# One more narrow matmul in front of each item of an expert layer's up product

**Trace summary.** How to read it: one execution, slowest core, us unless ns; L and a number is a source line. 1 busy time by engine, 2 the same in 40 slices (tenths; PEclk the granted TensorE clock), 3 DMA queues, 4 the chain that set the end, 5 groups by cost and what they waited for, 6 DMA issues and landing times.

```text
span 2157.0 us, 35090 instructions
## 1 busy us (share of the span) xinstructions
PE 2078.4 (96%) x13569; PEld 1818.3 (84%) x13569; DVE 1369.9 (64%) x2082; ACT 996.5 (46%) x1630; POOL 278.0 (13%) x357
## 2 busy tenths in 40 slices
PE   6999999999999899996999999999999999999996
PEld 4778888888878677775999999999999999999995
DVE  3664648995994677757555655556565665656557
ACT  5923554344631545532444544445444444445455
POOL 0001000000001011020011112111221112111120
PEclk9999999999999999998999999999999999999998
DMA  7464333333327665456366665576665765667565
GB/s 258 151 246 133 107 106 99 124 114 91 120 85 235 234 205 192 150 197 245 119 219 229 234 213 195 199 248 214 203 217 184 272 201 184 217 216 249 199 235 224
DMA packets 188285, 407.95 MB, mean 189 GB/s; under 512 B 15956, under 2 KB 53396, under 8 KB 187300
## 3 DMA queue, kind: packets, MB, share of 16 engines
q1 hardware_dynamic: 162212, 318.36, 42.8%
q0 software_dynamic: 25984, 88.39, 12.6%
HBM read 329.59 MB, written 77.12 MB: 189 GB/s over the span
## 4 chain that ended last, share of the span: by engine, by line
PE 77%; DVE 11%; DMA 4%; ACT 3%; issue 3%; SPq 2%; POOL 0%; DVEq 0%; ACTq 0%; POOLq 0%
PE bh L55 11%; PE bh L57 11%; PE bh L56 11%; PE bank L55 7%; PE bank L57 7%; PE bank L56 7%; PE eby L55 5%; PE eby L57 5%; PE eby L56 5%; DVE acc L854 4%; DMA wraw<-in_w_in_dram 1%; PE ebt L2295 1%; PE bank L1037 1%; DVE over L2019 1%; PE bank L1419 1%
## 5 line engine op out<-in xcount | busy, mean ns | idle before, releaser
L55 PE MATMUL bh<-xt_hi,shi 128*128 128x256 f32 x2048 | 573.6, 280 | 2.6 <-DVE slo L2449 2.0
L57 PE MATMUL bh<-xt_hi,slo 128*128 128x256 f32 x2048 | 571.6, 279 | 0.0
L56 PE MATMUL bh<-xt_lo,shi 128*128 128x256 f32 x2048 | 571.4, 279 | 0.0
L2449 DVE TENSOR_TENSOR slo<-raw,shi 128x1024 fp32r<-128x1024 f32 x384 | 456.2, 1222 | 156.1 <-ACT shi L2357 152.0
L2357 ACT ACTIVATE shi<-raw 128x1024 fp32r<-128x1024 f32 x384 | 390.5, 1054 | 128.4 <-PE eby L57 126.6
L55 PEld LDWEIGHTS bh<-xt_hi,shi 128*128 128x128 f32 x2048 | 384.4, 188 | 3.7 <-issue 2.4
L57 PEld LDWEIGHTS bh<-xt_hi,slo 128*128 128x128 f32 x2048 | 385.0, 188 | 0.0
L56 PEld LDWEIGHTS bh<-xt_lo,shi 128*128 128x128 f32 x2048 | 383.1, 187 | 0.6
L55 PE MATMUL bank<-h_hi,whi 128*128 128x512 f32 x704 | 283.2, 402 | 0.2 <-DVE wlo L717 0.2
L56 PE MATMUL bank<-h_lo,whi 128*128 128x512 f32 x704 | 275.7, 392 | 0.0
L57 PE MATMUL bank<-h_hi,wlo 128*128 128x512 f32 x704 | 275.5, 391 | 0.0
(11 more groups left out here) (347 smaller groups left out, 3119.4 us busy)
## 6 DMA issues: line engine op xcount, KB each, us to landing
raw<-in_exp_w_dram SPq DMA_DIRECT2D x96, 2048.0 KB, 11.0
uT<-stage POOLq DMA_DIRECT2D x72, 256.0 KB, 2.7
xb<-in_ada_w_dram SPq DMA_DIRECT2D x24, 512.0 KB, 5.7
wraw<-in_w_in_dram SPq DMA_DIRECT2D x22, 512.0 KB, 5.3
adaw<-in_ada_w_dram SPq DMA_DIRECT2D x8, 1024.0 KB, 9.5
xb<-in_x_dram SPq DMA_DIRECT2D x16, 512.0 KB, 4.5
xt<-in_x_dram POOLq DMA_DIRECT2D x16, 512.0 KB, 5.4
x2d<-xt POOLq DMA_DIRECT2D x16, 512.0 KB, 3.1
```

Of the source, the lines that this page charges most:

```text
L55: nc.tensor.matmul(out, w_hi, x_hi, start=start, stop=False)
L56: nc.tensor.matmul(out, w_hi, x_lo, start=False, stop=False)
L57: return nc.tensor.matmul(out, w_lo, x_hi, start=False, stop=stop)
L2449: nc.vector.tensor_tensor(item_dst(slo, n), item_src(n), item_dst(shi, n), ALU.subtract).then_inc(S["w_lo_ready"], 1)
```

**Starting point.**

| what | before |
|---|---|
| time, median of 2 runs | 2161.82 us |
| time of the profiled execution | 2158.75 us |
| its span | 2157.0 us |
| TensorE (PE) busy | 2078.4 us, 96% |
| TensorE weight loads (PEld) busy | 1818.3 us, 84% |
| VectorE (DVE) busy | 1369.9 us, 64% |
| ScalarE (ACT) busy | 996.5 us, 46% |
| TensorE's share of the chain that ended last | 77% |
| mean granted TensorE clock | 0.988 of full speed |

**Reference program.**

```python
xs = h[bidx, idx]                       # 16 experts, 256 tokens each, 1024 wide
hid = silu(einsum('becd,edf->becf', xs, w1)) * einsum('becd,edf->becf', xs, w3)
y = einsum('becf,efd->becd', hid, w2) * gate[..., None]
x = x + m_lat[5] * zeros_like(h).at[bidx, idx].add(y)
```

**Patch.** In front of each of the 16 items of an expert's up product, behind the wait for the item's weights, one more matmul is issued. It multiplies the item's first block of high weights by the first 64 to 184 columns of `xt_hi` (64 for item 0, 8 more for each following one) and writes the bank `bt[0]`, which nobody reads before the next expert's transposes overwrite it.

```diff
     NI, NR = 24, 4
+    FIRST_STEP, STEP = 64, 8
     FD = KD
...
                         for m in range(2):
                             n = 2 * f + m
                             pe.wait_ge(S["w_lo_ready"], e * NI + (n + 1))
+                            width = FIRST_STEP + STEP * n
+                            nc.tensor.matmul(bt[0][:, 0:width], shi[n % NR][:, 0:P], xt_hi[:, 0, 0:width], start=True, stop=True)
                             for k in range(KD):
                                 c = slice(k * P, (k + 1) * P)
                                 last = mm3(nc, bh[f % 2][:, m * CAP:(m + 1) * CAP], shi[n % NR][:, c], slo[n % NR][:, c],
```

**Outcome.** Change in run time: +1.2%.

| what | before | after |
|---|---|---|
| time, median of 2 runs each | 2161.82 us | 2187.47 us (2186.67 to 2188.26) |
| ratio, 95% interval | | 1.0119 [1.0067, 1.0170] |
| time of the profiled execution | 2158.75 us | 2188.26 us |
| its span | 2157.0 us | 2186.6 us |
| first to last matmul of the experts | 1098.5 us | 1125.4 us |

The kernel is 25.65 us slower by the medians, 1.2%, clearly slower and within 2%. The timed runs of before lie 4.9 us apart and the profiled spans differ by 29.6 us, so the experts' own stretch is the better ruler. It grew by 26.9 us. The first matmul of the experts starts 2.7 us later (1041.20 for 1038.51 us); all that lies ahead of it the change does not touch.

What follows compares the result with a forecast made beforehand. TensorE was taken to set the end in the experts' up product, without gaps. 256 added matmuls at about 118 ns give 30 us (20 us at the transposes' 79 ns); it took 29 us, so 2191 us, range 2178 to 2219.

Steps and rivals of the forecast that it cites:

- TensorE sets the end in the experts, so all that it is held for is added: Experts' up product: TensorE's matmuls follow without a gap, so added holding time adds fully; VectorE, ScalarE and DMA gain slack.
- By columns alone 14.6 us, a lower bound: 256 added matmuls, 31,744 columns in all, at 256 columns in 118 ns: 14.6 us, a lower bound.
- A narrow matmul leaves the next weight load bare, the same slot at any width: Added matmuls: too narrow to hide the next weight load, so each costs about 118 ns whatever its width, 30 us.
- The slot is 118 ns: Each added matmul: a load that a 256-column matmul just hides sets about 118 ns; 256 of them, 30 us.
- The idle time: Up product's matmuls at line 55: TensorE sat idle for only 2.6 us in all before the 2048 of them.
- The rival, four passes for a narrow product, to 2217 us: Added matmuls: narrow 4-byte products stream columns in four passes, about 55 us more, about 2217 us; chance one in four.

**Why the prediction came out.**

The prediction said 2191 us, +29 us, from 2178 to 2219; the kernel took 2187.47 us, +25.65 us. The main cause: each added matmul holds TensorE for 113 ns, almost whatever its width (64 to 184 columns), because the 128 weight columns of the matmul behind it take that long to load. TensorE is never idle in experts 0 to 14, so these grew by 27.2 us, 15 x 16 x 113 ns. The last expert did not grow, since its end is not set by TensorE.

- **TensorE sets the end in the experts, so all that it is held for is added.** Right for experts 0 to 14: it was busy for 1027.0 of 1027.0 us there before and for 1054.2 of 1054.2 us after. Wrong for the last expert, where the prediction charged 16 slots, 1.8 us, and gave the other engines only slack. There the chain that ended last goes over a load of rows for the final stage and then over ScalarE and VectorE. From the end of that load to the last matmul of the experts it is 44.0 us before and after, and also with two added matmuls per item (44.0 to 44.1 us in every variant measured). Only the first added slots, ahead of the load's issue, counted (0.5 us), and the load itself happened to take 0.8 us less, so the last expert became 0.3 us shorter. That is why 16 experts x 1.81 us = 29.0 us became 26.9 us in the experts' stretch.
- **By columns alone 14.6 us, a lower bound.** Right as a bound, and not the price: items with 64 and with 176 added columns both took 2.94 us.
- **A narrow matmul leaves the next weight load bare, the same slot at any width.** Right, and shown by four runs. With the added matmul's own weights cut to 32 columns (its load 80 ns shorter) the kernel was still 27.0 us slower, so it is not its own load. With two such thin matmuls, the one followed by a thin load cost 27 to 77 ns, its columns. With the full matmul twice, both cost 112 ns, so it is no price of changing the bank. Widened to 192 to 432 columns, the slot stayed at 109 to 113 ns up to 240 columns and grew only from there, by 0.46 ns per column.
- **The slot is 118 ns.** Mis-sized, the step of the sum that missed: it is 113 ns. The prediction took the 118 ns at which 256-column matmuls follow each other for the length of the load that they hide, but something a little longer than the load sets that pace: at 256 columns an added matmul took 118 ns too, where 240 columns took 111. What it is stays open, since in other variants, with two added matmuls per item, some items ran their 256-column matmuls at 113.3 ns each. 256 x 5 ns is 1.3 us.
- **The idle time.** The prediction read TensorE's 2.6 us of waits in front of the up product's items as small. 2.0 us of them lay in the last expert, and its idle time fell from 3.35 to 1.22 us: with its end set elsewhere, added work there fills idle time. How much of it is left varies, though: with the added matmul's weights cut to 32 columns and the same slots, 2.2 us stayed. The total of +25.65 us by the medians, 1.2 us under the growth of the experts' stretch, is within what the two timed runs of before differ by, 4.9 us.
- **The rival, four passes for a narrow product, to 2217 us.** Refuted. Four passes over 176 columns would take some 290 ns at the full clock, and over 64 columns 107 ns; both items took the same 2.94 us. The 128-column transposes, 79 ns each, were no guide to either: the loads of this product lie 48 ns longer in the records (188 for 140 ns).

The Trainium skill's page "TensorE: Matmul & The Clock Gate", section "LDWEIGHTS (loading the stationary operand)", puts a weight load at its columns divided by 1.2 GHz, 107 ns for 128 columns and 27 ns for 32. An estimate by that rule is a slot of 107 ns and an added time of 27 us; the measured slot is 112 to 113 ns. Its difference between 128 and 32 columns, 80 ns, is the difference of the records, 188 against 108 ns.

**What to carry to other kernels.**

A matmul costs the longer of its own column stream and the load of the NEXT matmul's weights: here 112 to 113 ns for 128 weight columns of float32r, so that narrowing a matmul below some 240 columns (measured down to 64) saves nothing as long as a full set of weights follows it. Read a matmul's price from the distance between its neighbours, not from its record, and charge added work only in the stages where the chain that ended last runs over that engine: here 15 of 16 experts.

**What the runs showed of the hardware that was not expected.**

The same stream of 256-column matmuls runs at one of two paces, 117.8 or 113.3 ns each, and keeps it for a whole item. The granted clock is 1.00 at both. Before the change every item ran at 117.8 ns. With two 152-column matmuls of 32 weight columns in front of each item, items 1 to 15 ran at 113.3 ns (all but two of these 240), and the kernel with 512 added matmuls (2183.61 us, +24.7 us) was no slower than the one with 256 thin ones (+27.0 us). With the widths differing from item to item, the fast ones were those behind 152 and 160 columns, wherever these stood in the expert; behind 136 columns it went both ways. A single added matmul never brought it, whatever its width, and once it came in the first expert behind two full matmuls of 128 to 144 columns, so the width is not the whole condition. The faster pace for the whole up product would be worth 16 x 384 x 4.5 ns = 28 us, an estimate from these two paces. How to get it without paying for added matmuls was not tried.

The page "TensorE: Matmul & The Clock Gate" of the Trainium skill, section "Back-to-back issue gap", puts an isolated gap at N / 2.4 GHz plus 2.5 ns, an estimate of 109 ns for 256 columns. Neither pace here reaches that; the faster one lies 4 ns above it.
